# Spreading the first tile's expert choice over more slabs, and moving eleven dot products to the last slabs

### What does this kernel compute?

```python
def block(xb):                       # 128 tokens; 5 such blocks: 1 of context, 4 latent
    q = (xb @ wq).reshape(PEER_BLOCK, PEER_HEADS, PEER_DQ)
    q1, q2 = q[..., :PEER_DQ // 2], q[..., PEER_DQ // 2:]
    s1 = jnp.einsum('nhd,hkd->nhk', q1, keys1)
    s2 = jnp.einsum('nhd,hkd->nhk', q2, keys2)
    v1, i1 = lax.top_k(s1, 16)
    v2, i2 = lax.top_k(s2, 16)
    cand = (v1[..., :, None] + v2[..., None, :]).reshape(PEER_BLOCK, PEER_HEADS, 256)
    vals, ci = lax.top_k(cand, 16)
    e = take(i1, ci // 16) * N_KEYS + take(i2, ci % 16)
    g = jax.nn.softmax(vals, axis=-1)
    a = jax.nn.gelu(jnp.einsum('nd,nhkd->nhk', xb, u_tab[e]))
    return jnp.einsum('nhk,nhkd->nd', g * a, v_tab[e])
```

### What does the change do?

In the second 16 slabs (counted by `k`), the two `decide_side` steps stand in slabs 1 and 3 in place of 1 and 2, and `normalise` and `table_rows` in slab 4 in place of 3. The eleven single dot products of slabs 5 to 15 are taken out. In the last slabs each `dot(1)` becomes `dot(2)`; the dot products of the four tiles between keep their number per slab, each with a row number lower by eleven. The rows are gathered in the same order, a gather being issued when the dot product four rows earlier is done.

```diff
                 TILE_DOTS = (1, 1, 1, 2)
+                SIDES = (1, 3)
                 n = 0
...
                     if k == 0:
                         decide_first(0)
-                    elif k < 3:
-                        decide_side(0, k - 1)
-                    elif k == 3:
+                    elif k in SIDES:
+                        decide_side(0, SIDES.index(k))
+                    elif k == 2 * len(SIDES):
                         normalise(0)
                         table_rows()
                     n = route(1, k, n)
-                    if k >= 5:
-                        dot(1)
                 for t in range(NTD):
                     tile(t, t < NTD - 1)
...
                     else:
-                        dot(1)
+                        dot(2)
```

### What did one profiled run look like?

How to read it: one execution, slowest core, us unless ns; L and a number is a source line. 1 busy time by engine, 2 the same in 40 slices (tenths; PEclk the granted TensorE clock), 3 DMA queues, 4 the chain that set the end, 5 groups by cost and what they waited for, 6 DMA issues and landing times. The chain is left out here.

```text
span 2465.1 us, 33782 instructions
## 1 busy us (share of the span) xinstructions
PE 2270.6 (92%) x11984; PEld 1244.1 (50%) x11984; DVE 1850.8 (75%) x4125; ACT 1188.8 (48%) x1631; POOL 422.4 (17%) x395
## 2 busy tenths in 40 slices
PE   6799998897787998989999999998999999999997
PEld 3466665443454673435555555554444444444443
DVE  2566544554677655788979797994599999999999
ACT  1565463325566834542222223555665555555553
POOL 0011110000010210021212122442022222222220
PEclk9899999898898998999999999999999999999999
DMA  9565562000754944457787878899688887777781
GB/s 386 215 210 176 183 212 73 9 24 3 282 183 154 340 165 155 158 197 243 249 291 252 306 246 298 296 334 398 233 308 298 312 295 292 292 293 297 290 302 68
DMA packets 192077, 574.31 MB, mean 233 GB/s; under 512 B 18465, under 2 KB 52033, under 8 KB 184257
## 3 DMA queue, kind: packets, MB, share of 16 engines
q1 hardware_dynamic: 113872, 329.69, 38.8%
q0 software_dynamic: 47104, 167.80, 18.5%
q10 hardware_dynamic: 30960, 75.07, 7.8%
HBM read 455.48 MB, written 117.00 MB: 232 GB/s over the span
## 5 line engine op out<-in xcount | busy, mean ns | idle before, releaser
L297 PE MATMUL u_ps<-h_hi,lin_hi 128*128 128x512 f16 x1024 | 399.3, 390 | 9.2 <-PEq L74 9.2
L297 PE MATMUL u_ps<-h_lo,lin_hi 128*128 128x512 f16 x1024 | 398.2, 389 | 0.0
L297 PE MATMUL u_ps<-h_hi,lin_lo 128*128 128x512 f16 x1024 | 397.7, 388 | 0.0
L279 DVE SCALAR_TENSOR_TENSOR lin_lo<-lin_raw,lin_wsc,lin_hi 128x1024 f16<-128x1024 f32 x132 | 169.1, 1283 | 162.6 <-ACT lin_hi L273 162.3
L2346 PE MATMUL ps_w<-oh_buf 128*128 128x128 f16 x1024 | 281.3, 275 | 1.1 <-ACT region L2056 1.0
L1949 POOL DMA_INDIRECT row<-u_rows_dram,picked x128 | 168.8, 1319 | 651.1 <-DVE dot_junk L2127 466.4
L1886 POOL DMA_INDIRECT row<-v_dram,picked x128 | 177.4, 1386 | 536.0 <-DVE acc L2475 450.3
L273 ACT ACTIVATE lin_hi<-lin_raw,lin_wsc 128x1024 f16<-128x1024 f32 x132 | 151.1, 1146 | 191.0 <-DVE lin_wsc L138 141.4
L2586 PE MATMUL y_ps<-region 128*128 128x512 f16 x512 | 194.7, 380 | 1.4 <-PEq L1890 1.4
L2588 PE MATMUL y_ps<-region 128*128 128x512 f16 x512 | 194.7, 380 | 0.0
L2587 PE MATMUL y_ps<-region 128*128 128x512 f16 x512 | 194.6, 380 | 0.0
(11 more groups left out here) (398 smaller groups left out, 4416.1 us busy)
## 6 DMA issues: line engine op xcount, KB each, us to landing
lin_raw<-w_all_dram SPq DMA_DIRECT2D x132, 512.0 KB, 6.0
act_scratch<-activated ACTq DMA_DIRECT2D x128, 256.0 KB, 4.4
wgt_scratch<-region ACTq DMA_DIRECT2D x64, 512.0 KB, 6.1
region<-v_dram SPq DMA_DIRECT2D x15, 2048.0 KB, 7.5
oh_buf<-v_dram SPq DMA_DIRECT2D x15, 2048.0 KB, 7.5
proj<-w_mod_dram SPq DMA_DIRECT2D x16, 1536.0 KB, 12.0
act_buf<-w_all_dram SPq DMA_DIRECT2D x38, 512.0 KB, 4.3
lin_hi<-split_scratch SPq DMA_DIRECT2D x64, 256.0 KB, 3.3
```

What stands on the lines that cost most here:

```text
L279: nc.vector.scalar_tensor_tensor(out=self.lo[b][:], in0=self.raw[b][:], scalar=self.wsc[:, self.col(b)], in1=self.hi[b][:], op0=ALU.mult, ...
L297: last = nc.tensor.matmul(self.ps[b % 2][:, half, 0:ts.stop - ts.start], w_[:, kc, :], x_[:, kc, ts], start=(j == 0 and kc == 0), stop=(j ...
```

### How long did it take before?

| | before |
|---|---|
| median of 3 runs | 2458.07 us (2448.03 to 2462.87) |
| profiled execution, its own time | 2466.9 us |
| its span in the trace | 2465.1 us |
| PE busy | 2270.6 us (92%) |
| DVE busy | 1850.8 us (75%) |
| ACT busy | 1188.8 us (48%) |
| POOL busy | 422.4 us (17%) |
| DMA, mean over the span | 233 GB/s |

### What did the forecast say?

TensorE was taken to set the pace where the change acts, except for one hole awaiting a late scale. A gain of 3 us less 2 us charged for gathers gave about -1 us: 2457 us, range 2446 to 2467.

### Faster or slower?

New time over old: 1.0055, so slower.

| | before | after |
|---|---|---|
| median | 2455.49 us (2448.03 to 2462.87) | 2468.74 us (2464.08 to 2474.76) |
| ratio | | 1.0055, 95% interval 1.0034 to 1.0077 |
| span of the profiled execution | 2465.1 us | 2473.0 us |

The change made the kernel slower by about 13 us. The two profiled executions differ by 7.9 us only, since both were long ones for their kernels (before 2466.9 us against a median of 2455.5, after 2474.8 against 2468.7); so the traces are compared stretch by stretch.

The account below looks back on a forecast made before the run.

Parts of the forecast that it names:

- The way to end slower that it named: Last slabs: gathers delay slab loads and weight stores one for one, 14 us less a gain of 3, about 2469 us.
- The dot products' own time on VectorE: Last slabs: arithmetic of the eleven moved dot products is hidden, as VectorE is half idle there (30.3 of 60 us).
- part moves into the emptier stretch behind. I charge 2 us.: Last slabs: 5.8 MB more gathers, 14.5 us of traffic, partly moving to the stretch behind; charged 2 us.
- the gain in the first slabs, 3 us: Second half's first slabs: TensorE reaches the eighth slab perhaps 3 us earlier, more if shorter holes keep the clock up.
- One hole of TensorE: Slabs deciding tile 0: TensorE's 8.1 us stand shrinks to about 4 us, with a 4.3 us side moved away.
- the next pair's scale: Slabs deciding tile 0: the moved side delays this scale, which should come no earlier than its present 1061.3 us.
- a second hole: Behind the first hole: TensorE wants the next pair's scale sooner than it comes and stands some 4 us.
- the shorter hole would keep TensorE's clock up: Behind the first hole: left open; if so, TensorE gains more than 3 us by the eighth slab.
- that VectorE time returns little: Slabs 5 to 15: removing eleven dot products, 1.2 us each, returns little because TensorE already bounds these slabs.

### Why was the prediction wrong?

The forecast was no change, 2457 us in a range of 2446 to 2467; the kernel took 2468.7 us, 13 us more than before. The way to end slower that it named (the gathers delay the slab loads and stores one for one, about 2469 us) gives the measured time, though not quite the path to it, as told below.

**Main cause.** Each of the eleven dot products that were moved to the last slabs takes along a gather of 128 rows of 4 KB, 0.52 MB, and the last slabs are the place where the DMA engines were already full (share 1.01, 399 GB/s from 1660 to 1720 us). Eleven gathers are 5.8 MB, which at 399 GB/s is 14.5 us; from the last slab but seventeen to the last one the change took 121.0 us where it had taken 105.6, so 15.4 us more. Less the 3.3 us gained in the first slabs that is 12.1 us, near the 13.2 measured. With the last eleven gathers left out and all dot products kept, the kernel took 2457.5 us (ratio to before 1.0006) and the stretch 105.2 us. With all gathers kept and the last twenty dot products cut to 64 of 1024 columns, it took 2470.3 us (1.0047). The dot products' own time on VectorE was hidden, as forecast. From issue to landing a slab load of 512 KB took 13.2 us in the median from 1655 to 1772 us, and 9.1 before.

The Trainium skill says in "DMA: Bandwidth & Descriptors", section "Issuing engines are not separate DMA queues", that transfers started by different engines run on the same 16 DMA engines and interleave. The trace agrees: the gathers are issued by GpSimd, the slab loads by SyncE, and ScalarE waited 28.7 us for slab loads after the change against 8.5 before.

**The step that failed.** The prediction worked out 14.5 us of added traffic and charged 2 us of it: "part moves into the emptier stretch behind. I charge 2 us." It gave no reason for the other 12.5. The emptier stretch was there (213 GB/s from 1720 to 1775 us before), but the added traffic did not move into it (197 GB/s there after): the gathers were asked for during the last slabs, ahead of the loads that TensorE needed next, so it was the slab loads that came later. The term was 2 us and measured 15.4. The largest piece, 9.4 us, was lost at one load: that of the last slab, which stands in SyncE's queue behind 2 MB of gate weights and activations for the second table. With that load issued ahead of those 2 MB the changed kernel took 5.0 us more than the kernel before (ratio 1.0022) in place of 13.2, and the last slabs 110.7 us in place of 121.0. The same swap in the kernel before measured 0.9986 (0.9967 to 1.0004), so the order was harmless until the gathers came.

With that swap the same 5.8 MB cost 5.1 us in the last slabs, not 14.5. So the nearness of 14.5 and 15.4 is partly chance: what the bytes cost hung on which load stood behind them. A part of the 5.1 us, about 2, was not lost at slab loads at all but where VectorE waited for a gathered row and a scale behind it came late; the prediction did not name that path.

**What held: the gain in the first slabs, 3 us.** One hole of TensorE shrank from 8.1 to 3.8 us (forecast: about 4), the next pair's scale stayed where it was, and the stretch from the second of the slabs in which tile 0 is decided to the first slab of the next tile took 85.2 us in place of 88.5. The details came out otherwise, so the right number is partly luck. The forecast put a second hole at some 4 us, and it is 0.8. It left open whether the shorter hole would keep TensorE's clock up, and it did not: in the 5 us behind the hole the granted clock was 0.51 before and 0.53 after, about the lower of its two levels (1.2 of 2.4 GHz). Both kernels lose about as much by that, and the gain is the holes' own: 8.1 us before, 3.8 and 0.8 after.

**A point that was only half right.** "The eleven dot products, 1.2 us each, come out of slabs that TensorE already bounds; that VectorE time returns little." Alone it does return little: with the dot products moved and the choice not spread, the stretch took 87.7 us. But with the choice spread and the dot products left in place it took 87.6. Each part alone gives 0.8 us and both together 3.3. With the choice spread alone ScalarE waited 23.7 us for late scales in the 60 us around and behind the first hole, 13.1 with the dot products gone, and TensorE had three more holes of 0.9 to 1.6 us in place of one of 0.8. We read this as a backlog on VectorE, handed on by the spreading, that it works off only when the slabs behind are free of dot products.

### What carries over to other kernels?

Work that is moved for the sake of one engine takes its transfers along: before moving it, add its bytes to the DMA traffic of the place it goes to. Where that place already shows a share near 1, as here, charge the bytes in full at the rate of that stretch unless you can name what lets them wait (here 14.5 us by the rate, 15.4 measured). An emptier stretch behind the full one took nothing off here, since the new transfers stood ahead of loads that the bottleneck needed. Then look at what stands last in the queue that feeds the bottleneck: here 9.4 of the 15.4 us collected at one load, and issuing it ahead of 2 MB that were needed later gave most of that back.

### What did the runs show of the hardware that was not expected?

Issuing can itself be held up. Timeline of SyncE of the kernel after, with the time an issue took in the second column:

```profile
1713.05 0.68 SPq L417 DMA_DIRECT2D region<-wgt_scratch  x1
1713.76 6.50 SPq L419 DMA_DIRECT2D region<-act_scratch  x1
1720.31 6.54 SPq L212 DMA_DIRECT2D lin_raw<-w_all_dram  x1
```

and of the kernel before:

```profile
1714.81 0.68 SPq L417 DMA_DIRECT2D region<-wgt_scratch  x1
1715.53 1.25 SPq L419 DMA_DIRECT2D region<-act_scratch  x1
1719.61 0.62 SPq L212 DMA_DIRECT2D lin_raw<-w_all_dram  x1
```

The 1 MB load of activations took 6.50 us to issue in place of 1.25, and the last slab's 512 KB load behind it 6.54 in place of 0.62; its data were used 18.7 us after its issue began (1739.02), against 11.4 us before the change. All three runs with the full set of moved gathers and the old order of loads show this (4.9 to 7.1 us for that load of activations, 6.3 to 6.7 for the last slab), and none of the runs without them that keep this order (0.65 to 1.25 and 0.34 to 0.62 us). What decides it is not shown: the engines' share was 1.03 to 1.04 at this place both before and after.

A hole costs more than its length. Busy time by stretch of the kernel after, around TensorE's longest hole in the last slabs:

```profile
1731.50:1740.20 8.70, 0.35 (x2) 0.00 (x0) 0.00 (x0) 1.18 (x3) 0.00 (x0) 0.78 1.05 389
1740.20:1749.00 8.80, 8.73 (x27) 3.63 (x28) 3.22 (x7) 5.66 (x6) 0.00 (x0) 0.63 0.37 137
1749.00:1754.20 5.20, 5.20 (x27) 2.56 (x26) 1.83 (x3) 3.93 (x6) 0.00 (x0) 1.00 0.14 54
```

After standing for 8.4 us, to 1740.2 us, TensorE had a granted clock of 0.63 of full in the mean, most of that stretch at the lower of its two levels (1.2 of 2.4 GHz), and the next slab took 8.8 us, the one after it, with as many matmul records (27) and a clock of 1.00, 5.2. After the 3.8 us hole that ended at 1052.1 us the granted clock was 0.53 over 5.4 us, after the 8.1 us hole of the kernel before 0.51 over 5.1 us.
